# Gate and up products of a gated MLP as seven block products (Strassen), in a two-layer decoder step on one core

## The chip, the core and the metric

One NeuronCore of one Trainium2 chip runs one step of a two-layer decoder as a single program. The time is device microseconds of that core from the program's start to its end; lower is better. Before the change three runs took 2698.07, 2703.12 and 2711.36 us (median 2703.12).

The core has five engines with a queue of instructions each: TensorE (PE, matrix products into PSUM; its weight loads are shown apart as PEld), VectorE (DVE), ScalarE (ACT), GpSimd (POOL) and SyncE (SP, which here only issues DMA transfers). Each works its queue in order and waits for semaphores that others raise.

## The reference

A trunk of two layers handles a prompt of 1024 tokens and 8 sample tokens (1032 in all, rows of 1024 numbers). Each layer has a mixer (convolution and attention in layer 0, matrix memory and pooling in layer 1) and a gated MLP with D_FF = 2816. The change is in the MLP:

```python
def conv_ffn(h, w_up, conv_w, conv_b, w_down, prev):
    z = h @ w_up
    g, u = jnp.split(z, [D_FF], axis=-1)
    g_c, new_prev = causal_dwconv(g, prev, conv_w)
    return (jax.nn.silu(g_c + conv_b) * u) @ w_down, new_prev
...
        hp = rms_norm(xp, norm_ffn[layer])
...
        f, fnew = conv_ffn(hp, w_up[layer], ffn_conv_w[layer], ffn_conv_b[layer], w_down[layer],
                           jnp.zeros((b, FFN_CONV_W - 1, D_FF), hp.dtype))
        xp = xp + f
```

`w_up` is 1024 x 5632 (2816 gate columns, then 2816 up columns), `w_down` 2816 x 1024. Everything is float32.

## The kernel before

Activations lie transposed: 128 rows on the partitions, the 1032 tokens along the free axis, eight such row blocks for 1024 numbers. A weight unit is 128 output rows by 1024 inputs, 512 KB.

**Products.** A float32 operand is split in two parts of a shorter type: the high part (a copy by ACT into float32r) and the rest (a subtraction by POOL or DVE). A product is then three: high by high, high weight by rest, rest by high. `passes` (L752) does these three for each third of the tokens: 344 columns, one PSUM bank. A unit has 8 input blocks x 3 banks x 3 = 72 instructions into one PSUM tile of three banks; there are two such tiles, `G[0]` and `G[1]`. Each instruction brings its weight load of 128 columns.

**The MLP before** (L1105 to L1147 on TensorE): the first two units (gate and up of row block 0) are done third by third, while DVE still norms the next third (`thirds_of`, L812). Then a hardware loop (`Fori`) runs ten times: gate and up of two row blocks (four units), then the down products of the two row blocks before (`down`): eight output tiles of 18 products each, which DVE adds to the residual in `XT` (L2101). The last two down units are done third by third again (`down_thirds`, L1105).

**The other engines.** SP and ACT bring the units from DRAM to `WRAW` (three buffers); ACT copies to `WHI` (L1301, L1633), POOL subtracts to `WLO` (L2354); a buffer is free when its products are done. ACT takes the gate tile out of PSUM (L1601), DVE convolves it (L1912 to L1917, five operations), ACT applies Silu (L1605), DVE multiplies by the up tile in PSUM (L2151), ACT and POOL split the result (L1610, L2471) into `HIDH` and `HIDL` for the down products.

**The norm in front** (`residual` on DVE, `project` on ACT, `projected` on POOL): for each third, TensorE sums squares and spreads the reciprocal root; DVE scales eight row blocks (`normed`, L1828), ACT makes the high part (L1344), DVE or POOL the rest (L1815, L2360). The order of all these calls is written out by hand in each engine's part.

## Time and profile before

| What | Value |
|---|---|
| timed runs | 2698.07, 2703.12, 2711.36 us |
| profiled execution, span | 2703.9 us |
| TensorE busy | 95% of the span, 16810 products |
| VectorE, ScalarE, GpSimd busy | 45%, 25%, 33% |
| MLP of layer 0, of layer 1 on the time line | about 703 to 1450 us, about 1920 to 2680 us |
| DRAM read, written | 261.27 MB, 20.07 MB |

How to read it: the engines overlap, so only the one that the others wait for sets the time, and that can be another one in each stage. How fast products follow each other is read from their starts. The page also gives the clock that TensorE was granted, as a share of full speed.

### The profile page before, as it was taken

The numbers are of one execution on the slowest core, as the hardware profiler recorded it, in microseconds if no ns is written. First come the engines' busy times: TensorE is split into PE (matmuls) and PEld (weight loads), VectorE is DVE, ScalarE is ACT, GpSimd is POOL, SyncE is SP. The second block draws the span as 40 slices with busy tenths as digits, with TensorE's granted clock in tenths as the row PEclk, the third lists the DMA queues.
The fourth block names the chain that finished last, engine by engine and source line by source line (L and its number), as shares of the span: only waits on it lengthen the run. The fifth ranks groups of instructions, "written<-read, shape, count | busy, mean of one in ns | idle before, by whom it ended". The sixth has DMA issues, their size and how long they took to land.

```text
span 2703.9 us, 41413 instructions
## 1 busy us (share of the span) xinstructions
PE 2565.5 (95%) x16810; PEld 2446.5 (90%) x16810; DVE 1224.8 (45%) x1491; ACT 670.0 (25%) x942; POOL 882.3 (33%) x554
## 2 busy tenths in 40 slices
PE   5989978999999999999998999879999999999996
PEld 4989954669999999999997999879999999999996
DVE  5989886442533333333336303162533333333335
ACT  4311144542321111111123222221321111111121
POOL 2766541002333333333332212242333333333330
PEclk9999978999999999999999999989999999999998
DMA  3887779983111111111111213312111111111111
GB/s 142 289 284 257 258 275 327 332 302 118 40 47 47 47 47 47 47 47 47 47 53 32 106 41 62 130 51 102 40 48 47 47 47 47 47 47 47 47 42 63
DMA packets 122774, 282.87 MB, mean 105 GB/s; under 512 B 20101, under 2 KB 24070, under 8 KB 122154
## 3 DMA queue, kind: packets, MB, share of 16 engines
q1 hardware_dynamic: 86218, 168.75, 17.6%
q10 hardware_dynamic: 36160, 111.61, 13.4%
q8 instruction: 71, 1.16, 0.2%
q0 software_dynamic: 288, 1.05, 0.1%
q14 instruction: 37, 0.30, 0.0%
HBM read 261.27 MB, written 20.07 MB: 104 GB/s over the span
## 4 chain that ended last, share of the span: by engine, by line
PE 76%; DVE 12%; DMA 3%; issue 3%; ACT 2%; SPq 1%; POOL 1%; POOLq 0%; DVEq 0%; ACTq 0%
PE G L756 64%; DVE KTMP L1884 3%; DVE XT L1867 2%; PE G L808 2%; DMA XT<-in_ck 2%; PE M L969 2%; PE G L846 2%; PE G L1116 1%; PE G L1010 1%; SPq L641 1%; PE G L1038 1%; PE M L1061 1%; DVE QT L1828 1%; DVE KT L1811 1%; DVE HLO L1815 1%
## 5 line engine op out<-in xcount | busy, mean ns | idle before, releaser
L756 PE MATMUL G<-HHI,WHI 128*128 128x344 f32 x3312 | 1064.5, 321 | 16.3 <-DVE XT L1941 9.1
L756 PE MATMUL G<-HLO,WHI 128*128 128x344 f32 x3312 | 1058.9, 320 | 0.0
L756 PE MATMUL G<-HHI,WLO 128*128 128x344 f32 x3312 | 1058.3, 320 | 0.0
L2354 POOL TENSOR_TENSOR WLO<-WRAW,WHI 128x1024 fp32r<-128x1024 f32 x192 | 464.4, 2424 | 1281.6 <-ACT WHI L1633 827.6
L756 PEld LDWEIGHTS G<-HHI,WHI 128*128 128x128 f32 x3312 | 624.5, 189 | 19.9 <-issue 19.0
L756 PEld LDWEIGHTS G<-HLO,WHI 128*128 128x128 f32 x3312 | 624.3, 189 | 0.3
L756 PEld LDWEIGHTS G<-HHI,WLO 128*128 128x128 f32 x3312 | 624.1, 188 | 0.0
L2101 DVE TENSOR_TENSOR XT<-XT,G 128x1032 f32<-128x1032 f32 x172 | 211.5, 1230 | 347.9 <-PE G L756 347.7
L756 PE MATMUL G<-HIDH,WLO 128*128 128x344 f32 x960 | 308.5, 321 | 0.0
L756 PE MATMUL G<-HIDH,WHI 128*128 128x344 f32 x960 | 307.1, 320 | 0.0
L756 PE MATMUL G<-HIDL,WHI 128*128 128x344 f32 x960 | 305.9, 319 | 0.0
L1633 ACT ACTIVATE WHI<-WRAW 128x1024 fp32r<-128x1024 f32 x108 | 112.2, 1055 | 490.4 <-PE G L756 490.4
L2397 POOL TENSOR_TENSOR XT<-XT,QB 128x1024 f32<-128x1024 f32 x64 | 154.4, 2421 | 97.0 <-DMA XT<-in_ck 89.5
L756 PEld LDWEIGHTS G<-HIDH,WLO 128*128 128x128 f32 x960 | 180.9, 188 | 0.0
L756 PEld LDWEIGHTS G<-HIDL,WHI 128*128 128x128 f32 x960 | 180.7, 188 | 0.0
L756 PEld LDWEIGHTS G<-HIDH,WHI 128*128 128x128 f32 x960 | 180.3, 188 | 0.0
L1884 DVE TENSOR_REDUCE KTMP<-XT 128x16 f32<-128x1024 f32 x128 | 151.0, 1215 | 9.1 <-POOL XT L2397 3.3
L1301 ACT ACTIVATE WHI<-WRAW 128x1024 fp32r<-128x1024 f32 x84 | 88.4, 1056 | 197.8 <-PE G L756 188.2
L1601 ACT ACTIVATE KT<-G 128x1032 f32<-128x1032 f32 x44 | 45.4, 1032 | 331.7 <-PE G L756 324.4
L1912 DVE TENSOR_SCALAR KT<-KT,FPB 128x1024 f32<-128x1024 f32 x22 | 16.6, 754 | 234.2 <-ACT KT L1601 234.2
L1912 DVE TENSOR_SCALAR VTOK<-KT,FPB 128x1024 f32<-128x1024 f32 x22 | 16.6, 754 | 231.5 <-ACT KT L1601 231.5
L2471 POOL TENSOR_TENSOR HIDL<-VTOK,HIDH 128x1032 fp32r<-128x1032 f32 x40 | 95.4, 2405 | 0.0
(332 smaller groups left out, 2762.0 us busy)
## 6 DMA issues: line engine op xcount, KB each, us to landing
WRAW<-in_w ACTq DMA_DIRECT2D x192, 512.0 KB, 3.6
XT<-in_ck SPq DMA_DIRECT2D x256, 256.0 KB, 4.7
HF<-in_cv SPq DMA_DIRECT2D x176, 256.0 KB, 4.7
XT<-in_cv SPq DMA_DIRECT2D x80, 256.0 KB, 4.5
XT<-in_xp SPq DMA_DIRECT2D x2, 4096.0 KB, 16.8
x_scr<-XT SPq DMA_DIRECT2D x1, 4128.0 KB, 12.2
XT<-x_scr SPq DMA_DIRECT2D x1, 4128.0 KB, 13.3
out_y<-XT SPq DMA_DIRECT2D x2, 1376.0 KB, 5.4
```

Source lines behind the costliest of these rows:

```text
L756: mm = pe.matmul(out[:, c], w, x[:, c * TC:(c + 1) * TC], start=first and n == 0, stop=last and n == 2)
L808: mm = pe.matmul(out[:, b], w, third(x[:, k], b), start=k == 0 and r == 0, stop=k == ND - 1 and r == 2)
L846: mm = pe.matmul(psum_tile(t + j)[:, bank], w, third(x[:, k], b), start=k == 0 and r == 0, stop=k == ND - 1 and r == 2)
L969: mm = pe.matmul(M1[j * VB_ROWS:(j + 1) * VB_ROWS, :], weights, VSLOT[value_home(g)][:, j], start=g % 8 == 0, stop=g % 8 == 7)
L1301: A(WHI[:, u % SLOTS], WRAW[:, u % SLOTS], ACT.Copy).then_inc(w_hi, 1)
L1633: A(WHI[:, v % SLOTS], WRAW[:, v % SLOTS], ACT.Copy).then_inc(w_hi, 1)
L1867: TT(ring, ring, row.rearrange("p (a f) -> p a f", a=1).to_broadcast([P, KD, NW * P]), ALU.mult).then_inc(kd_mul, 1)
L1884: nc.vector.tensor_reduce(KTMP[:, (g // 8) % 2, at:at + 2].rearrange("p g h -> p (g h)"), pages.rearrange("p g (h d) -> p (g h) d", d=HD), ...
L2101: free(TT(by3(XT[:, m]), by3(XT[:, m]), psum_tile(t + m), ALU.add), t + m)
L2354: TT(WLO[:, s], WRAW[:, s], WHI[:, s].bitcast(F32), ALU.subtract).then_inc(w_lo, 1)
L2397: TT(ring, ring, QB[:, b % 2:b % 2 + 1, :].to_broadcast([P, PG - KD, NW * P]), ALU.mult).then_inc(k_mul, 1)
L2471: TT(rest[:, jj], HR[jj], high[:, jj].bitcast(F32), ALU.subtract).then_inc(hid_lo, 1)
```

## The change

Gate and up of one row block are taken as a 2 x 2 block matrix (gate and up; first and second half of the 1024 inputs), the normed activations as another (halves of the inputs; two halves of each third of the tokens, 172 columns each). The 2 x 2 product is then formed from seven block products in place of eight (Winograd's form of Strassen's scheme), for row blocks 1 to 21 of each layer; block 0 stays as it was, third by third. What goes with it:

- **Operands.** Of each third DVE also makes four differences of activation blocks (`operand_adds`), which ACT and DVE or POOL split (`turned_to_high`, `operand_low`). Of each row block's weights DVE makes four sums (`weight_sum`), ACT seven high parts (`op_high`), POOL seven rests (`op_low`).
- **Products.** A block product (`product`) is 4 input blocks x 2 pieces x 3 = 24 instructions: 12 of 172 columns (half of the first third) and 12 of 2 x 172 (halves of the other two, one bank). It goes to one of four PSUM regions of two banks. The order is P1, P2, P5, P6, P3, P4, P7; P6 and P7 accumulate onto P1, P3 onto P5.
- **Results.** ACT copies four of the accumulated products to SBUF (`copy_product`), DVE adds the shared one (`combine`): two halves of the gate row, two of the up row. Convolution, Silu and gating follow per row block, with one buffer each.
- **Order.** All gate and up products of a layer come first. The gated rows go to DRAM (`hidden_rows`) and come back in pairs for the down products, which now stand behind one another. For them a fourth buffer of split weights is used. The loop is written out.
- Some semaphores are merged, some buffers are laid over others, and a table of the pooling weights is loaded later.

```diff
+ALPHA, BETA, GAMMA = (0, 3), 1, 2
+N_OPS = 7
+P1, P2, P5, P6, P3, P4, P7 = range(N_OPS)
+X_B11, X_T1, X_B21, X_B22, X_T2, X_T4, X_T3 = range(N_OPS)
+MOVES = (X_B11, X_B21, X_T1, X_T2, X_B22, X_T4, X_T3)
+HALF = TC // 2
+S1, S3, S2, S4 = range(4)
+HPAIRS = NF - 1
...
+            def mlp(layer):
+
+                sp.wait_ge(w_lo, U_D[layer])
+                raws_in(layer, 1)
+                sp.wait_ge(sq_psum, column_sums(2 * layer + 1, 2))
+                raws_in(layer, 2)
+                for p in range(1, NF):
+                    if p + 2 < NF:
+                        sp.wait_ge(op_lo_ready, product_count(layer, p, P7))
+                        raws_in(layer, p + 2)
+                    sp.wait_ge(hid_ready, layer * NF + p)
...
+                def product(i, k, starts, ends):
+
+                    x = MOVES[i]
...
+                    out = product_at(k)
+                    for c in range(4):
+                        at = slice(c * P, (c + 1) * P)
+                        for b in range(2):
+                            dst = out[:, 1:BANKS] if b else out[:, 0]
+                            xhi = by_halves(op_tail(x, 0)[:, c]) if b else op_hi(x, 0)[:, c]
+                            xlo = by_halves(op_tail(x, 1)[:, c]) if b else op_lo(x, 0)[:, c]
+                            for r, (w, v) in enumerate(((whi, xhi), (whi, xlo), (wlo, xhi))):
+                                mm = pe.matmul(dst, w[:, at], v, start=starts and c == 0 and r == 0,
+                                               stop=ends and c == 3 and r == 2, skip_group_check=True)
+                    mm.then_inc(product_done, 1)
...
+                def pair(p):
+
+                    alpha = ALPHA[p % 2]
...
+                    weights_ready(P1)
+                    if p > 2:
+                        pe.wait_ge(combined, sums_count(layer, p - 2, 3))
+                    product(P1, alpha, True, True)
+                    weights_ready(P2)
+                    if p == 1:
+                        for t in (td - 2, td - 1):
+                            pe.wait_ge(tile_free[t % 2], freed(t))
+                    else:
+                        pe.wait_ge(product_copied, copied_count(layer, p - 1, P4))
+                    product(P2, BETA, True, True)
+                    weights_ready(P5)
+                    if p == 1:
+                        pe.wait_ge(t_lo_dve, turned_low(layer, X_T1, 2))
+                    product(P5, GAMMA, True, True)
+                    weights_ready(P6)
+                    if p == 1:
+                        pe.wait_ge(t_lo_pool, turned_low(layer, X_T2, 2))
+                    pe.wait_ge(combined, sums_count(layer, p, 0))
+                    product(P6, alpha, False, True)
+                    weights_ready(P3)
+                    pe.wait_ge(product_copied, copied_count(layer, p, P5))
+                    product(P3, GAMMA, False, True)
+                    weights_ready(P4)
+                    if p == 1:
+                        pe.wait_ge(t_lo_dve, turned_low(layer, X_T4, 2))
+                    product(P4, BETA, True, True)
+                    weights_ready(P7)
+                    if p == 1:
+                        pe.wait_ge(t_lo_pool, turned_low(layer, X_T3, 2))
+                    pe.wait_ge(combined, sums_count(layer, p, 1))
+                    product(P7, alpha, False, True)
...
-                thirds_of(2 * layer + 1, [unit_tile(ub + r, tb + r) for r in range(2)])
-                for r in range(2, 4):
-                    plain_unit(ub + r, tb + r)
-                with pe.Fori(0, FI - 1) as i:
-                    for r in range(4):
-                        t = tb + 4 + r
-                        unit(ub + 4 + r, t, i * 6 + t // 2, i * 6 + (ub + 4 + r + 1))
-                    pe.wait_ge(w_lo, i * 6 + (ub + 10))
-                    down(tb + 8, ub + 8, lambda v: i * 6 + v, i * 2 + (layer * NF + 2))
-                pe.wait_ge(w_lo, ub + 6 * FI)
-                down_thirds(2 * layer + 2, tb + 12 * FI - 8, ub + 6 * FI - 2)
+                thirds_of(2 * layer + 1, [unit_tile(U_P[layer] + r, T_F[layer] + r) for r in range(2)])
+                for p in range(1, NF):
+                    pair(p)
+                pe.wait_ge(product_copied, copied_count(layer, NF - 1, P4))
+                for c in range(FI - 1):
+                    down(c)
+                down_thirds(2 * layer + 2, td + 8 * (FI - 1), ud + 2 * (FI - 1))
...
+            def op_high(layer, p, i):
+
+                if i in (P1, P2, P4):
+                    act.wait_ge(up_loaded[p % 2], 32 * up_loads(layer, p))
+                else:
+                    act.wait_ge(sums_ready, sums_count(layer, p, {P5: S1, P6: S2, P3: S4, P7: S3}[i]))
+                if p > 1:
+                    act.wait_ge(product_done, product_count(layer, p - 1, i))
+                else:
+                    act.wait_ge(tile_done, T_F[layer] + (2 if i >= 3 else 0))
+                A(op_weights(i, 0), op_source(p, i), ACT.Copy).then_inc(op_hi_ready, 1)
...
+                def copy_product(p, i):
+
+                    act.wait_ge(product_done, product_count(layer, p, i))
+                    if i == P2:
+                        act.wait_ge(conv_done, layer * NF + p)
+                        act.wait_ge(fout_ready, layer * NF + p)
+                        dst, src = token_half(GATE, 0), BETA
+                    elif i == P5:
+                        if p > 1:
+                            act.wait_ge(combined, sums_count(layer, p - 1, 3))
+                        dst, src = G5[:], GAMMA
+                    elif i == P3:
+                        dst, src = token_half(GATE, 1), GAMMA
+                    else:
+                        act.wait_ge(hid_out, 16 * (layer * NF + p))
+                        dst, src = token_half(HRB[:], 0), BETA
+                    A(dst, product_at(src), ACT.Copy).then_inc(product_copied, 1)
...
+                op_high(layer, 1, P6)
+                op_high(layer, 1, P3)
+                turned_to_high(layer, 8, 9)
+                silu(0)
+                op_high(layer, 1, P4)
...
+                    elif p > 1:
+                        op_high(layer, p + 1, P1)
+                        copy_product(p, P2)
+                        op_high(layer, p + 1, P2)
+                    else:
+                        copy_product(p, P2)
+                    copy_product(p, P5)
...
+                    if p == 1:
+                        turned_to_high(layer, 9, 12)
+                        op_high(layer, 1, P7)
+                        op_high(layer, 2, P1)
+                        op_high(layer, 2, P2)
+                    if more:
+                        for i in (P5, P6, P3, P4):
+                            if i in (P3, P4):
+                                copy_product(p, i)
+                            op_high(layer, p + 1, i)
+                        silu(p)
+                        op_high(layer, p + 1, P7)
...
+                    else:
+                        act.wait_ge(op_lo_ready, product_count(layer, p, P7))
+                        load(ud + 1)
+                        load(ud + 2)
+                        high(ud)
+                        copy_product(p, P3)
+                        hidden(0)
+                        copy_product(p, P4)
+                        high(ud + 1)
+                        high(ud + 2)
...
+            def operand_adds(n, b):
...
+                if b:
+                    dve.wait_ge(tile_done, T_F[layer])
+                dve.wait_ge(h_raw, (n * BANKS + b + 1) * ND)
+                first, second = (HNB[:].rearrange("p c (h t) -> p c h t", h=2)[:, :, h] for h in range(2))
+                for x, dst, one, other in ((X_T1, op_hi(X_T3, b, True), second[:, 0:4], first[:, 0:4]),
+                                           (X_T2, op_lo(X_T2, b, True), second[:, 4:8], op_hi(X_T3, b, True)),
+                                           (X_T4, op_lo(X_T4, b, True), first[:, 4:8], op_lo(X_T2, b, True)),
+                                           (X_T3, op_lo(X_T3, b, True), second[:, 4:8], second[:, 0:4])):
+                    TT(dst, one, other, ALU.subtract).then_inc(t_added, 1)
+                    dve.wait_ge(t_added, adds_count(layer, b, x))
...
-                later_thirds(n)
+                operand_adds(n, 0)
+                normed(n, 1, 0, 4)
+                invert(n, 2)
+                normed(n, 1, 4, ND)
+                operand_adds(n, 1)
+                weight_sum(layer, 1, S1)
+                weight_sum(layer, 1, S3)
+                operand_low(layer, X_T4, 0)
+                normed(n, 2)
+                operand_adds(n, 2)
+                operand_low(layer, X_T1, 0)
+                weight_sum(layer, 1, S2)
+                weight_sum(layer, 1, S4)
+                operand_low(layer, X_T4, 1)
+                operand_low(layer, X_T1, 1)
...
+                def gated(j):
+
+                    dve.wait_ge(silu_done, layer * NF + j + 1)
+                    if j:
+                        dve.wait_ge(combined, sums_count(layer, j, 3))
+                    else:
+                        dve.wait_ge(tile_free[(tp + 1) % 2], freed(tp + 1))
+                    TT(HRB[:], HRB[:], CCB[:], ALU.mult).then_inc(hid_ready, 1)
...
+                def combine(p, which):
+
+                    alpha = product_at(ALPHA[p % 2])
+                    if which < 2:
+                        dst = token_half(GATE, which)
+                        dve.wait_ge(product_copied, copied_count(layer, p, (P2, P3)[which]))
+                    else:
+                        dst = token_half(HRB[:], which - 2)
+                        dve.wait_ge(product_done, product_count(layer, p, P7))
+                        dve.wait_ge(product_copied, copied_count(layer, p, P4))
+                    TT(dst, alpha, G5[:] if which == 3 else dst, ALU.add).then_inc(combined, 1)
...
+                operand_low(layer, X_T1, 2)
+                conv_gate(0)
+                for p in range(1, NF):
+                    if p == 1:
+                        combine(1, 0)
+                        operand_low(layer, X_T4, 2)
+                        gated(0)
+                    else:
+                        combine(p - 1, 2)
+                        combine(p - 1, 3)
+                        gated(p - 1)
+                        combine(p, 0)
+                    if p + 1 < NF:
+                        for which in (S1, S3, S2, S4):
+                            weight_sum(layer, p + 1, which)
+                    combine(p, 1)
+                    conv_gate(p)
+                combine(NF - 1, 2)
+                combine(NF - 1, 3)
+                gated(NF - 1)
...
+                for b in range(BANKS):
+                    operand_low(layer, X_T3, b)
+                op_low(layer, 1, P7)
+                for p in range(1, NF):
+                    if p + 1 < NF:
+                        for i in (P1, P2, P5, P6, P3):
+                            op_low(layer, p + 1, i)
+                        states(p)
+                        for i in (P4, P7):
+                            op_low(layer, p + 1, i)
+                    else:
+                        low(ud)
+                        hidden(0)
+                        low(ud + 1)
+                        states(p)
+                        low(ud + 2)
+                for c in range(FI - 1):
+                    if c:
+                        low(ud + 2 * c + 2)
+                    low(ud + 2 * c + 3)
+                    hidden(c + 1)
+                low(ud + NF)
```

The engines' queues at three places, without times. TensorE in the middle of an MLP; a name before the arrow is the PSUM tile, behind it stand activations and weights. Before, the end of the second up unit in the loop and the start of the down products:

```order
L756 MATMUL G1<-HHI,WLO 128x344
L1143 REGISTER_ALU
L1126 ISA [waits w_lo]
L1129 REGISTER_ALU [waits hid_lo]
L756 MATMUL G0<-HIDH,WHI 128x344 [waits tile_free0]
L756 MATMUL G0<-HIDL,WHI 128x344
L756 MATMUL G0<-HIDH,WLO 128x344
```

Now, the end of P1 and the start of P2 of row block 2:

```order
L1374 MATMUL PS<-HI12,UWC 128x2x172
L1374 MATMUL PS<-LO12,UWC 128x2x172
L1374 MATMUL PS<-HI12,UWC 128x2x172
L1374 MATMUL PS<-HI0,UWC 128x172 [waits product_copied,op_lo_ready]
L1374 MATMUL PS<-LO0B,UWC 128x172
L1374 MATMUL PS<-HI0,UWC 128x172
```

Runs of products of 344 columns have become three of 172 and three of 2 x 172, with a wait at each block product.

VectorE in front of the MLP, between the second third of the norm and the third. Before:

```order
L1828 SCALAR_TENSOR_TENSOR QT<-XT,PRM,M1 128x344 [waits h_lo_dve]
L1828 SCALAR_TENSOR_TENSOR QT<-XT,PRM,M1 128x344 [waits h_lo_pool]
L1815 TENSOR_TENSOR HLO<-QT,HHI 128x344 [waits h_hi]
L1828 SCALAR_TENSOR_TENSOR QT<-XT,PRM,M0 128x344 [waits sq_psum]
L1828 SCALAR_TENSOR_TENSOR QT<-XT,PRM,M0 128x344
```

Now:

```order
L2205 SCALAR_TENSOR_TENSOR HNB<-XT,PRM,M1 128x344 [waits h_lo_dve] x2
L2189 TENSOR_TENSOR LO12<-HNB,HI12 128x2x172 [waits h_hi]
L2507 TENSOR_TENSOR HI12_raw<-HNB 128x4x172 [waits h_raw,tile_done]
L2507 TENSOR_TENSOR LO12_raw<-HNB,HI12_raw 128x4x172 [waits t_added]
L2507 TENSOR_TENSOR LO12_raw<-HNB,LO12_raw 128x4x172 [waits t_added]
L2507 TENSOR_TENSOR LO12_raw<-HNB 128x4x172 [waits t_added]
L2525 TENSOR_TENSOR UWC_raw<-WRAW 128x512 [waits tile_done,up_loaded1,t_added]
L2528 TENSOR_TENSOR WRAW<-WRAW 128x512 [waits sums_ready]
L2513 TENSOR_TENSOR LO0C<-LO0C_raw,HI0 128x688 [waits t_hi]
L2205 SCALAR_TENSOR_TENSOR HNB<-XT,PRM,M0 128x344 [waits h_lo_dve,sq_psum]
```

Seven operations stand between two thirds that followed each other directly.

ScalarE at row block 0, behind the last third. Before:

```order
L1601 ACTIVATE KT<-G0 128x1032 [waits tile_done]
L1301 ACTIVATE WHI<-WRAW 128x1024 [waits tile_done,w_loaded2]
L1287 DMA WRAW<-in_w 128x1024 [waits w_lo]
L1605 ACT_TABLE_LOAD
L1605 ACTIVATE KT<-KT,FPB 128x1032 [waits conv_done]
```

Now (`CCB` is the convolved gate row, `UWE` split weights, `GUP` the gate row that P6 waits for):

```order
L1922 ACTIVATE UWE<-WRAW 128x512 [waits tile_done,sums_ready] x2
L1934 ACTIVATE HI12<-LO12_raw 128x4x172 [waits t_added]
L1943 ACT_TABLE_LOAD
L1943 ACTIVATE CCB<-CCB,FPRM 128x1032 [waits conv_done]
L1922 ACTIVATE UWE<-WRAW 128x512 [waits tile_done,up_loaded1]
L1967 ACTIVATE GUP<-PS 128x3x172 [waits fout_ready,conv_done,product_done]
L1967 ACTIVATE G5<-PS 128x516 [waits product_done]
```

The copy of P2 of row block 1 (L1967 to `GUP`) stands behind the Silu of row block 0.

## Rows read from the trace of the kernel before

**Rows 1.** The page: its head, and the granted clock in 40 slices (tenths).
```profile
span 2703.9 us, 41413 instructions
...
PEclk9999978999999999999999999989999999999998
```

**Rows 2.** The page: the chain that ended last, by engine and by line.
```profile
PE 76%; DVE 12%; DMA 3%; issue 3%; ACT 2%; SPq 1%; POOL 1%; POOLq 0%; DVEq 0%; ACTq 0%
PE G L756 64%; DVE KTMP L1884 3%; DVE XT L1867 2%; PE G L808 2%; DMA XT<-in_ck 2%; PE M L969 2%; PE G L846 2%; PE G L1116 1%; PE G L1010 1%; SPq L641 1%; PE G L1038 1%; PE M L1061 1%; DVE QT L1828 1%; DVE KT L1811 1%; DVE HLO L1815 1%
```

**Rows 3.** Windows: PE, PEld, DVE, ACT, POOL busy (instructions), clock, DMA share, GB/s.
```profile
1000.00:1300.00 300.00, 300.00 (x1913) 300.00 (x1913) 108.56 (x90) 53.22 (x52) 90.79 (x62) 1.00 0.14 44
2000.00:2300.00 300.00, 300.00 (x1914) 300.00 (x1913) 107.40 (x89) 53.91 (x52) 94.60 (x66) 1.00 0.15 46
1437.50:1440.80 3.30, 2.91 (x10) 2.91 (x11) 0.00 (x0) 0.00 (x0) 2.67 (x2) 0.50 0.52 143
```

**Rows 4.** Time line, restart after the thirds: start us, us, engine, line, operation [idle before].
```profile
733.54 0.18 PEld L756 LDWEIGHTS G<-HHI,WHI 128*128 128x128 f32 x1 [0.99 <-issue]
733.57 0.40 PE L756 MATMUL G<-HHI,WHI 128*128 128x344 f32 x1 [0.73 <-ACT KT L1601]
733.65 0.19 PEld L756 LDWEIGHTS G<-HLO,WHI 128*128 128x128 f32 x1
733.81 0.32 PE L756 MATMUL G<-HLO,WHI 128*128 128x344 f32 x1
...
733.97 0.32 PE L756 MATMUL G<-HHI,WLO 128*128 128x344 f32 x1
```

**Rows 5.** Time line of the attention: score products of 128 and of 256 columns.
```profile
436.99 0.33 PE L1010 MATMUL G<-HHI,HLO 64*128 64x128 f32 x2
...
437.15 0.28 PE L1010 MATMUL G<-KLO,HLO 64*128 64x128 f32 x2
...
437.26 0.28 PE L1010 MATMUL G<-HHI,QLO 64*128 64x128 f32 x2
...
454.45 0.28 PE L1010 MATMUL G<-KLO,HLO 64*128 64x256 f32 x2
...
454.56 0.29 PE L1010 MATMUL G<-HHI,QLO 64*128 64x256 f32 x2
```

**Rows 6.** Time line in front of the MLP of layer 0: DVE's norm, TensorE's second third.
```profile
715.10 1.06 DVE L1828 SCALAR_TENSOR_TENSOR QT<-XT,PRM,M 128x344 f32<-128x344 f32 x2 [1.03 <-PE M L797]
716.23 0.52 DVE L1815 TENSOR_TENSOR HLO<-QT,HHI 128x344 fp32r<-128x344 f32 x1
...
728.30 0.52 DVE L1815 TENSOR_TENSOR HLO<-QT,HHI 128x344 fp32r<-128x344 f32 x1
...
716.80 0.43 PE L808 MATMUL G<-HHI,WHI 128*128 128x344 f32 x1 [0.24 <-DVE HLO L1815]
```

**Rows 7.** Time line of the first convolution, with POOL and the Silu.
```profile
733.56 0.75 DVE L1912 TENSOR_SCALAR KT<-KT,FPB 128x1024 f32<-128x1024 f32 x1 [4.74 <-ACT KT L1601]
...
734.46 2.40 POOL L2354 TENSOR_TENSOR WLO<-WRAW,WHI 128x1024 fp32r<-128x1024 f32 x1 [4.47 <-ACT WHI L1301]
734.62 3.32 DVE L1914 SCALAR_TENSOR_TENSOR KT<-KT,FPB 128x1024 f32<-128x1024 f32 x1
...
738.24 1.29 DVE L1917 SCALAR_TENSOR_TENSOR KT<-KT,FPB 128x1032 f32<-128x1032 f32 x1
739.57 1.16 ACT L1605 ACTIVATE KT<-KT,FPB 128x1032 f32<-128x1032 f32 x1 [3.89 <-DVE KT L1917]
```

**Rows 8.** Time line of TensorE at the end of the MLP of layer 0.
```profile
1433.93 0.32 PE L756 MATMUL G<-HIDH,WLO 128*128 128x344 f32 x1
1437.89 0.65 PE L1116 MATMUL G<-HHI,WHI 128*128 128x344 f32 x1 [3.64 <-POOL WLO L2354]
```

**Rows 9.** The page: POOL's weight rests (count, busy us, mean ns, idle before).
```profile
L2354 POOL TENSOR_TENSOR WLO<-WRAW,WHI 128x1024 fp32r<-128x1024 f32 x192 | 464.4, 2424 | 1281.6 <-ACT WHI L1633 827.6
```

773 lines of the change are left out of this document (475 added, 298 removed).

## The prediction

> **What bounds the kernel now.** I read the page's head, then its chain, then windows of the two gated MLPs, then the time line where they begin and end, TensorE and its weight loads first, the other engines after.
>
> The profiled execution spans 2703.9 us [rows 1]; the three timed runs have a median of 2703.1, so what lies around the span does not show, and a sum made against the execution stands against the median as it is. The chain that ended last is TensorE for 76%, and 64% is the one line L756, the products over whole tiles [rows 2]. The page's clock line reads 9 (so 90% or more) in most slices [rows 1].
>
> In the middle of either MLP TensorE has 1913 or 1914 products of 344 columns in 300 us at a granted clock of 1.00, its 2.4 GHz level: 156.8 ns each [rows 3]. No other engine is half busy there (DVE 108, ACT 53, POOL 91 of 300 us), so what the change is worth in this stage is the time of its products, plus the waits it makes at the two ends of the stage.
>
> How one product comes by its 156.8 ns is in the restart at 733.5 us [rows 4]. Each product has a weight load of its own. The first load starts at 733.54, the second at 733.65, so a load of 128 columns takes some 0.11 us; from then on the loads start with the products (733.81, 733.97), that is, the next weights go in beside the product that runs, and one load only is ahead. A 344-column product is longer than that load and hides it. What a short one does stands in the attention: pairs of 128-column products of the same number type (two heads on two halves of the rows, started together) follow at 437.15 and 437.26, 0.11 us apart, and pairs of 256 columns at 454.45 and 454.56, also 0.11 us [rows 5]. Twice the columns take the same time: below some 256 columns the load sets the pace.
>
> **The products.** A row block of gate and up took two units of 72 products: 144 x 156.8 ns = 22.58 us. Now, for 21 of 22 blocks in a layer, seven block products of 24 instructions each: 84 of 172 columns and 84 of 344. In columns this is 7/8 of before. In time, by [rows 4, 5], the 172-column ones cost 0.110 us each and not half of 0.157: 84 x (0.110 + 0.157) = 22.4 us. Saved: 0.17 us a block, 42 blocks, 7 us. The bounds: 0.078 us per short product if its load hid altogether (19.8 us a block, 118 us saved), 0.125 us if the 14 ns by which 156.8 exceeds 344 columns at 2.4 GHz came on top of the load (1.1 us a block lost, 46 us). I take 0.110, the row nearest in width and of the same type.
>
> The Trainium skill, page "TensorE: Matmul & The Clock Gate", section "Back-to-back issue gap", gives about 81 ns for each product in a stream of load and product pairs at 128 columns. This trace has 110 ns there [rows 5], and the measurement decides; by the page's figure a 172-column product would cost about 0.10 us (estimate, the page's 81 ns and 44 columns more), and the blocks would give back some 45 us.
>
> **Beside the products, in the middle.** For each block DVE gets four weight sums (512 elements) and four combinations (516) in place of one of its two multiplications out of PSUM; ACT seven copies of 512 and four PSUM copies in place of two whole units; POOL seven rests of 512 in place of two of 1024. By size from [rows 6, 7, 9] (344 elements 0.52 us on DVE, 1032 1.29 us; POOL 1024 in 2.42 us; ACT 1032 in 1.16): DVE 8 x 0.7 + 1.3 + 6.0 (the convolution, 733.56 to 739.53) = 13 us, ACT 8 us, POOL 7 x 1.2 = 8.5 us and the state copies as before, of 22.4. TensorE covers all of it if each wait comes in time. The tightest is P6, which accumulates on P1's bank and waits for the first combination: copy 0.6 and addition 0.7 behind P2, against P5's 3.2 us: 1.9 us to spare. Behind the addition for P7 DVE runs the convolution, two combinations and the gating before it is back for that of P6: 0.6 + 0.7 + 6.0 + 1.4 + 1.3 + 0.7 = 10.7 us after P3, of 16 us. So I put nothing on it. The unrolled code and the 23 MB more a layer through DRAM I also put at nothing: the stage moves 44 GB/s and holds the DMA engines for 14% [rows 3]; if either starved TensorE, it would show as waits of P1.
>
> **The front of each MLP: a loss.** The first block is still computed in thirds of the tokens, and DVE, which norms the third that TensorE takes next, is given new work between the thirds. Before, DVE began the second third at 715.10, TensorE could begin at 716.80, and DVE was through with the last at 728.8 while TensorE had thirds until 732.8 [rows 4, 6]. Now:
> - Between the first and the second third stand four subtractions of 688 elements (0.9 us by size), 3.7 us. DVE had a wait of 1.0 us there (before 715.10), and up to 2 us more come free because a whole unit's rest on POOL no longer falls there. So 0.7 to 2.7 us: +1.7.
> - Between the second and the third stand four more, two weight sums and one rest: 3.7 + 1.4 + 0.9 = 6.0 us. DVE is 2 to 3.3 us ahead of TensorE there and needs 1.7 us from its first norm to TensorE's first product (715.10 to 716.80). A two-input operation of DVE does not run beside one of POOL: at 734.62 the 1024-element operation takes 3.32 us and ends 1.1 us after POOL's, at 738.24 a longer one takes 1.29 [rows 7]. POOL has 3 us of new rests in this place. So 4.4 to 8.7 us: +7.
> - Behind the last third DVE has four subtractions, four rests and two sums (8.7 us), then the convolution of block 0 (6.0), and ACT puts the Silu of block 0 (1.2), a weight copy and the copy of P2 (0.6 each) ahead of DVE's first combination (0.7), for which P6 waits. That is 17.8 us against P1, P2 and P5 (9.6 us) and the 2 to 3 us by which DVE is ahead: 5.2 us, up to 10 with POOL's rests on the same port: +7.
> - P7 of block 1 waits for the second combination, behind two sums for which POOL must first work off three rests of operands and three of weights (9 us from the copy of P5): 2 to 4 us: +2.5.
> - One or two of these are as long as the gap at the end of an MLP, after which the clock was granted at 0.50, its 1.2 GHz level, for 3.4 us [rows 3]: 1.5 to 3.2 us, +2.5. The wait that ended at 733.57 (0.7 us) goes.
>
> Together +20 us (13 to 28), and twice: +40. Whether DVE hides more of it is the largest choice here; no other work covers it, since TensorE is the one that waits.
>
> **From products to down products: a loss.** The down products begin when POOL has the first two units' rests and those of both reloaded rows. It must do two of 2.42 us (the rows) and one (the second unit) after ACT's copies behind P3 and P4, so ends 2.5 us after P7 at best, 7 with the convolution of the last block on the same port and a clock that falls: +4.5, twice +9.
>
> **The end of each MLP: a gain.** Before, the last two down units' weights were split only when the down products ahead of them were done; TensorE sat from 1433.93 to 1437.89 [rows 8], and again in the second layer. Now a fourth buffer lets ACT and POOL split a pair during the pair before. That is 3.8 us, and 1.6 of the 3.4 us at half clock behind it: -5.4, twice -11.
>
> **Sum.** 2703.9 - 7 + 40 + 9 - 11 = 2735 us. With the low ends of the waits 2718, with the high ones 2756.
>
> **Rivals.**
> *Loads hide (chance 0.07).* If a short product cost half a long one, a block would take 84 x (0.078 + 0.157) = 19.8 us, 118 us less for both layers, and with the waits above the time is about 2625 us: faster. At 0.10 us it would be 21.6 us a block, 41 us less, and 2701 us. For it: in [rows 4] a load runs wholly beside a product. Against: it takes 0.11 us and only one is ahead. It decides from a short product under 0.10 us.
> *The front is absorbed (0.18).* If DVE's new work ran faster than by size or beside POOL, the sum without the front is 2695, and with up to half of it 2716 us: no change that can be told. For it: DVE idles more than half of the MLP. Against: not in this place.
> *The shared port sets the pace (0.13).* POOL's 8.5 us and DVE's two-input operations (sums 2.8, gating 1.3, the convolution's 2.9) exclude each other as at 734.62 [rows 7]: 15.5 us of 22.4. It fits, but P6 and P7 have 1.9 us to spare; where a combination comes later than that, each us costs 42. At 1 to 3 us a block: 2777 to 2861 us.
> *As forecast (0.62):* 2718 to 2756 us.
>
> **How the numbers follow.** 0.5% (13.5 us) is about what a measurement can tell from no change here. Faster by more: the first rival and the edge of the second, 0.10. Within: most of the second and the low edge of the forecast, 0.20. Slower: 0.70. The range 2690 to 2775 leaves out most of the first rival and the third.
>
> **What would show it.** Right: 172-column products 0.11 us apart at full clock; a block every 22.4 us; TensorE idle between the thirds, before P6 of block 1 and before the first down products, released by DVE, ACT and POOL; no idle time at the last down products. Wrong: short products 0.08 us apart, or idle time before P6 and P7 in every block.

## The result

The changed kernel takes 2754.98 us (median of four runs, 2749.29 to 2759.64), the kernel before 2705.56 in its four: a ratio of 1.0184, 95% interval 1.0159 to 1.021. That is 49.4 us more, where 32 were forecast (2735); the time lies inside the range of 2690 to 2775, at the upper edge of the likeliest case (2718 to 2756). The sign came out as worked, and so did the gain at the end of each MLP; the products gave back nothing where 7 us were forecast, and the front and the turn to the down products cost more than forecast.

### The profile page after: what moved, and what is told of

It reads as the page before. It is cut to its first block and busy times, and to the rows that moved or that the text cites. A ratio compares the mean times of both kernels' runs of the same rounds, so it can differ in the third digit from the quotient of the medians.

```text
span 2757.9 us, 43477 instructions
## 1 busy us (share of the span) xinstructions
PE 2593.0 (94%) x17818; PEld 2472.8 (90%) x17818; DVE 1540.3 (56%) x1863; ACT 827.6 (30%) x1304; POOL 1107.7 (40%) x752
## 5 line engine op out<-in xcount | busy, mean ns | idle before, releaser
L1007 PE MATMUL G<-HHI,WHI 128*128 128x344 f32 x2496 | 725.9, 323 | 17.7 <-POOL WLO L2816 7.9
L1007 PE MATMUL G<-HHI,WLO 128*128 128x344 f32 x2016 | 648.2, 322 | 0.0
L1374 PE MATMUL PS<-HI,UWE 128*128 128x344 f32 (+1 forms) x2688 | 556.9, 300 | 8.9 <-DVE GUP L2606 5.3
L1007 PE MATMUL G<-HLO,WHI 128*128 128x344 f32 x1536 | 493.2, 321 | 0.0
L2816 POOL TENSOR_TENSOR WLO<-WRAW,WHI 128x1024 fp32r<-128x1024 f32 x94 | 232.4, 2481 | 559.3 <-ACT WHI L1611 559.3
L1374 PEld LDWEIGHTS PS<-HI,UWE 128*128 128x128 f32 x2688 | 442.2, 192 | 10.0 <-issue 10.0
L1374 PE MATMUL PS<-HI,UWC 128*128 128x172 f32 x2016 | 417.5, 299 | 5.6 <-DVE LO L2513 4.2
L2478 DVE TENSOR_TENSOR XT<-XT,G 128x1032 f32<-128x1032 f32 x172 | 211.4, 1229 | 346.5 <-PE G L1007 346.3
L1007 PEld LDWEIGHTS G<-HHI,WLO 128*128 128x128 f32 x2016 | 382.6, 190 | 0.0
L1374 PEld LDWEIGHTS PS<-HI,UWC 128*128 128x128 f32 x2016 | 330.3, 191 | 6.6 <-POOL UWE L2894 4.7
L1007 PEld LDWEIGHTS G<-HLO,WHI 128*128 128x128 f32 x1536 | 291.3, 190 | 0.3
```

Source lines behind the costliest of these rows:

```text
L1007: mm = pe.matmul(out[:, c], w, x[:, c * TC:(c + 1) * TC], start=first and n == 0, stop=last and n == 2)
L1374: mm = pe.matmul(dst, w[:, at], v, start=starts and c == 0 and r == 0, stop=ends and c == 3 and r == 2, skip_group_check=True)
L2478: free(TT(by3(XT[:, m]), by3(XT[:, m]), psum_tile(t + m), ALU.add), t + m)
L2816: TT(lo, WRAW[:, raw_slot(u)], hi.bitcast(F32), ALU.subtract).then_inc(w_lo, 1)
```

## The profile after

The head of the page, and the granted clock in 40 slices, as [rows 1]:

```profile
span 2757.9 us, 43477 instructions
...
PEclk9999978999899999999999999979999999999998
```

The span is 54.0 us longer. In the clock line the eleventh slice, where the MLP of layer 0 begins, now reads 8 and was 9.

The products first. TensorE's time line in the middle of the MLP of layer 0, and the first product of row blocks 3 and 21 (start, us, engine, line, operation; "x2" joins two rows):

```profile
802.95 0.24 PE L1374 MATMUL PS<-HI,UWC 128*128 128x172 f32 x1
...
900.08 0.46 PE L1374 MATMUL PS<-HI,UWC 128*128 128x172 f32 x2
900.38 0.32 PE L1374 MATMUL PS<-LO,UWC 128*128 128x344 f32 x1
900.54 0.40 PE L1374 MATMUL PS<-HI,UWC 128*128 128x344 f32 x2
900.78 0.27 PE L1374 MATMUL PS<-LO0A,UWC 128*128 128x172 f32 x1
900.89 0.46 PE L1374 MATMUL PS<-HI,UWC 128*128 128x172 f32 x2
...
1210.10 0.24 PE L1374 MATMUL PS<-HI,UWC 128*128 128x172 f32 x1
```

From 802.95 to 1210.10 are 18 row blocks: 22.62 us each. The pattern repeats every 0.81 us (900.08 to 900.89), three short and three long products: 0.27 us for one of each. Before, the loop ran from 733.57 [rows 4] to 1433.93 [rows 8] with 4464 products, 0.1569 us each, 22.60 us for 144. One eighth of the columns is gone, and the row block takes as long as it did.

Windows of the same kernel (PE, PEld, DVE, ACT, POOL busy and instructions, clock, DMA share, GB/s): the middle, the front of the first MLP, and two stretches at half clock; they answer to [rows 3]:

```profile
900.00:1000.00 100.00, 100.00 (x745) 100.00 (x744) 57.80 (x61) 33.15 (x53) 46.24 (x43) 1.00 0.25 78
715.00:781.00 66.00, 51.75 (x287) 50.37 (x286) 58.90 (x63) 30.38 (x51) 45.37 (x34) 0.82 0.13 40
732.60:739.40 6.80, 5.69 (x20) 5.69 (x21) 6.01 (x12) 5.02 (x11) 4.30 (x5) 0.50 0.00 0
1237.80:1241.20 3.40, 3.40 (x14) 3.40 (x13) 3.30 (x4) 2.11 (x2) 3.40 (x3) 0.50 0.55 159
```

In the middle TensorE never pauses, and no other engine is at 60%: no wait is hidden in the 22.62 us. At the front it works 51.75 of 66 us, DVE 58.9, and the mean clock is 0.82. The same 66 us of the kernel before:

```profile
715.00:781.00 66.00, 65.03 (x418) 64.67 (x417) 33.47 (x43) 23.64 (x32) 29.69 (x29) 1.00 0.15 43
```

From the first product of the first third to the end of row block 1, in layer 0 and layer 1; first the changed kernel, then, behind the dots, the kernel before:

```profile
701.51:780.27 78.76, 60.97 (x339) 59.31 (x338) 68.23 (x78) 33.42 (x59) 50.04 (x37) 0.83 0.15 47
1948.67:2026.52 77.85, 58.07 (x339) 55.74 (x338) 67.01 (x78) 33.41 (x58) 50.04 (x37) 0.87 0.15 48
...
703.09:756.17 53.08, 49.50 (x314) 47.81 (x313) 35.06 (x50) 21.74 (x34) 22.99 (x23) 1.00 0.17 50
1919.93:1973.79 53.86, 50.52 (x314) 49.19 (x313) 35.05 (x50) 21.74 (x34) 22.99 (x23) 0.97 0.16 50
```

So TensorE sits idle 14.2 us more in layer 0 (17.79 against 3.58) and 16.4 more in layer 1 (19.78 against 3.34), and it is busy 11.5 and 7.6 us longer over the same work.

Where TensorE waits at the front: its time line, only the products with more than 1 us of idle time ahead of them (in brackets: how long, and who ended it):

```profile
705.67 0.66 PE L1060 MATMUL G<-HI,UPW 128*128 128x344 f32 x1 [3.53 <-POOL LO0A L2822]
717.85 0.43 PE L1060 MATMUL G<-HI,UPW 128*128 128x344 f32 x1 [1.56 <-DVE LO L2189]
733.71 0.66 PE L1060 MATMUL G<-HI,UPW 128*128 128x344 f32 x1 [5.83 <-DVE LO L2189]
...
753.23 0.48 PE L1374 MATMUL PS<-HI,UWC 128*128 128x172 f32 x1 [2.11 <-DVE LO L2513]
760.00 0.48 PE L1374 MATMUL PS<-HI,UWE 128*128 128x172 f32 x1 [1.79 <-POOL UWE L2894]
774.13 0.48 PE L1374 MATMUL PS<-HI,UWE 128*128 128x172 f32 x1 [2.65 <-DVE GUP L2606]
```

They are, in order, a wait inside the first third (2.2 us in the kernel before), the second third, the last third, and P5, P6 and P7 of row block 1. The one at 760.00 names GpSimd, whose weight rest ended at that moment, but that rest is of P4's weights; what P6 waits for is the combination that DVE ended within 0.15 us of it.

And why DVE is late: its time line between the second third and the last, and the third difference behind the last (`HNB`, the normed third; 688 elements each):

```profile
723.37 0.87 DVE L2507 TENSOR_TENSOR HI_raw<-HNB 128x688 f32<-128x688 f32 x1
724.28 1.48 DVE L2507 TENSOR_TENSOR LO_raw<-HNB,HI_raw 128x688 f32<-128x688 f32 x1
725.79 1.85 DVE L2507 TENSOR_TENSOR LO_raw<-HNB,LO_raw 128x688 f32<-128x688 f32 x1
727.67 2.19 DVE L2507 TENSOR_TENSOR LO_raw<-HNB 128x688 f32<-128x688 f32 x1
...
732.02 1.05 DVE L2205 SCALAR_TENSOR_TENSOR HNB<-XT,PRM,M 128x344 f32<-128x344 f32 x2
...
741.66 2.23 DVE L2507 TENSOR_TENSOR LO_raw<-HNB,LO_raw 128x688 f32<-128x688 f32 x1
```

One such difference takes 0.87 us alone and up to 2.23 beside GpSimd. DVE begins the last third at 732.02; before, it was through with it at 728.82 [rows 6].

The two ends of the down products, TensorE's time line, as [rows 8]:

```profile
1232.57 0.31 PE L1374 MATMUL PS<-HI,UWE 128*128 128x344 f32 x1
1236.85 0.55 PE L1007 MATMUL G<-HHI,WHI 128*128 128x344 f32 x2 [3.98 <-POOL WLO L2816]
...
1464.81 0.32 PE L1007 MATMUL G<-HHI,UPW 128*128 128x344 f32 x1
1464.97 0.32 PE L1444 MATMUL G<-HHI,WHI 128*128 128x344 f32 x1
```

A wait of 4 us has come in at the turn; the one in front of the last two units is gone (0.16 us from start to start).

## The experiments

The runs of before beside them have medians from 2703.8 to 2705.3 us. A difference from the changed kernel is taken from its median above, 2754.98; one of a few us is not told apart from none.

**e1_alternate: short and long products in turn.** Is the 0.27 us a matter of three short ones in a row?

```
-                        for b in range(2):
-                            for r, (w, v) in enumerate(((whi, xhi), (whi, xlo), (wlo, xhi))):
+                        for r, (w, lo) in enumerate(((whi, 0), (whi, 1), (wlo, 0))):
+                            for b in range(2):
```

> The changed kernel with the products of each input block in alternating order (172 columns, 344, 172, 344, ...) in place of three of 172 and three of 344; every product and wait stays. In the profile of the changed kernel the three short and three long products of an input block take 0.803 us together: the first short one is followed after 0.078 us, the other two after 0.111 and 0.110, the first long one after 0.190, the others after 0.157; weight loads start 0.11 us apart among short products. Theory A (a load of 128 columns takes 0.11 us, the next one starts with the product in front, and a product may start some 0.08 us after its own load has started; three short ones in a row therefore wait for loads, while a long one leaves its load time to spare): a short and a long one in turn take 0.08 + 0.157 = 0.236 us, a row block 19.9 us in place of 22.6, 42 blocks some 114 us less: about 2640 us, faster than the kernel before, if no other engine takes over. Theory B (as in the prediction: each short product costs its load of 0.110 us wherever it stands): no change, 22.4 to 22.6 us a block and 2755 us. Theory C (another engine: VectorE with GpSimd on one port): the block falls only to 20.5 to 22 us and TensorE waits for combinations before P6 and P7 in every block: 2665 to 2730 us.

Measured: 2755.32 us, ratio 1.0195 (1.0176 to 1.0213). TensorE's time line, short and long in turn ("x2": a short one and the long one behind it):

```profile
900.06 0.43 PE L1373 MATMUL PS<-HI,UWE 128*128 128x172 f32 x2
900.33 0.24 PE L1373 MATMUL PS<-LO0A,UWE 128*128 128x172 f32 x1
900.41 0.35 PE L1373 MATMUL PS<-LO,UWE 128*128 128x344 f32 x1
900.59 0.43 PE L1373 MATMUL PS<-HI,UWE 128*128 128x172 f32 x2
```

The long one starts 0.08 us behind the short one, as theory A had it, but the next short one only 0.18 to 0.19 behind that: the pair takes 0.27 us again, a block 22.63. Theory A falls, and C with it. A start recorded 0.08 us behind a short product is not time gained; what counts is the sum over a pattern, and that is 0.11 + 0.157 in either order.

**e2_short_half: the short products cut to 86 columns.**

```
+                                if b == 0 and (c or r):
+                                    dst, v = out[:, 0, 0:86], v[:, 0:86]
```

> The changed kernel in which 11 of 12 products of 172 columns in each block product take only the first 86 columns; the other 86 columns of those products are left out. If the short products are paced by their weight loads (theories A and B), half the columns change nothing in the two of three that follow a load, and the one behind a long product is bound by 0.08 us from its load: a block stays within 0.1 us of 22.62 us, and the time within 5 us of 2755. If columns set their time (72 ns at 2.4 GHz for 172, 36 for 86), 77 products a block lose 36 ns, 2.8 us a block, 116 us in all: about 2639 us.

Measured: 2761.03 us, ratio 1.0217 (1.0193 to 1.0242); a block takes 22.63 us. The time line:

```profile
900.34 0.32 PE L1376 MATMUL PS<-LO,UWE 128*128 128x344 f32 x1
900.50 0.40 PE L1376 MATMUL PS<-HI,UWE 128*128 128x344 f32 x2
900.74 0.24 PE L1376 MATMUL PS<-LO0C,UWE 128*128 128x86 f32 x1
900.80 0.52 PE L1376 MATMUL PS<-HI,UWE 128*128 128x86 f32 x2
901.15 0.32 PE L1376 MATMUL PS<-LO,UWE 128*128 128x344 f32 x1
```

900.34 to 901.15 (the same product of the next input block) is 0.81 us as before. Half the columns save nothing: the columns do not set the pace of a short product.

**e3_operands_narrow: the front without its new operand work.**

```
-                    TT(dst, one, other, ALU.subtract).then_inc(t_added, 1)
+                    TT(dst[:, :, 0:8], one[:, :, 0:8], other[:, :, 0:8], ALU.subtract).then_inc(t_added, 1)
```

and the same for the high parts and rests of these operands.

> The changed kernel in which the four operand differences of each third, their high parts and their rests take 8 of 172 columns per block (the rest is left out), and the products that used them read normed operands instead; all waits and the order stay. It takes away nearly all new operand work of VectorE (12 differences and 6 rests of 688 elements, 0.9 to 2.2 us each), ScalarE and GpSimd in front of each MLP, but not the weight sums. Theory: the front loss (12.0 us in the thirds and 13.7 us in row block 1 of layer 0; 10.8 and 13.2 in layer 1) is VectorE's operand work with GpSimd's on the same port; without it the thirds lose 0 to 2 us, row block 1 keeps 3 to 6 us (the convolution and Silu ahead of the first combination, the weight sums), and the half clock behind the waits goes: 19 us less a layer, about 2717 us (2708 to 2727). Rival: the front loss comes from weights (raw loads on SyncE's queue, weight rests) or from the clock by itself: the time stays within 10 us of 2755.

Measured: 2718.48 us, ratio 1.0047 (1.003 to 1.0064): 36.5 us less than the changed kernel, 38 foretold. What TensorE still waits for from 690 to 800 us (waits: who, for whom, us in total, times, longest):

```profile
PE G L1060 <- POOL LO0A L2822: 3.5, 1, 3.5
PE G L1060 <- DVE LO L2189: 2.7, 2, 2.4
PE PS L1374 <- POOL UWE L2894: 0.6, 1, 0.6
```

The first wait, in the first third, is in the changed kernel too. Row block 1 takes 23.4 us (36.3 in the changed kernel), and the clock from 715 to 781 us is 0.97 in place of 0.82. So the operand work costs 37 us of the 49, and most of the half clock with it: the low clock comes with the waits and is not a cause of its own. The thirds still take 35.6 us in layer 0, where they took 30.5; behind the 3.5 us and the 2.4 us of wait stand 3.4 us at 0.50 each. That part was not followed up.

**e4_turn: the second down unit split ahead of the reloaded rows.**

```
                         high(ud)
+                        high(ud + 1)
                         copy_product(p, P3)
                         hidden(0)
                         copy_product(p, P4)
-                        high(ud + 1)
...
                         low(ud)
+                        low(ud + 1)
                         hidden(0)
-                        low(ud + 1)
```

> The changed kernel with the second down unit split ahead of the reloaded gated rows, on ScalarE (before the copy of P3 of the last block) and on GpSimd (before the two row rests of 2.4 us). Theory: TensorE waits 4.1 us at the turn from products to down products because GpSimd does 2 x 2.4 and 3.3 us of rests after the rows arrive at 1227.6 us, though it is idle from 1224.5 to 1228.7; with the unit in that gap the rows are ready at about 1233.5 us against 1232.7: the wait falls to 0.5 to 1.5 us and the 3.4 us at half clock behind it (1.7 us lost) may go: 3 to 5 us a layer, 2745 to 2749 us. Rival: the unit's load is not there in time, and GpSimd holds the rows up behind it: the wait stays or grows by up to 2 us a layer, 2755 to 2759 us.

Measured: 2754.70 us, ratio 1.0184 (1.0166 to 1.0203): nothing. TensorE's two waits there, and DVE's last convolution:

```profile
1232.33 0.55 PE L1007 MATMUL G<-HHI,WHI 128*128 128x344 f32 x2 [1.72 <-POOL HHI L2948]
1240.63 0.42 PE L1007 MATMUL G<-HHI,WHI 128*128 128x344 f32 x1 [2.42 <-DVE XT L2478]
```

```profile
1229.81 3.35 DVE L2291 SCALAR_TENSOR_TENSOR CCB<-GUP,FPRM,CCB 128x1024 f32<-128x1024 f32 x1
1233.45 3.45 DVE L2294 SCALAR_TENSOR_TENSOR CCB<-GUP,FPRM,CCB 128x1032 f32<-128x1032 f32 x1
1239.36 1.22 DVE L2478 TENSOR_TENSOR XT<-XT,G 128x1032 f32<-128x1032 f32 x1
```

The first wait falls from 4.0 to 1.7 us, as expected; a new one of 2.4 us stands before the third down tile, whose PSUM tile DVE frees (L2478) only behind the last convolution, and that runs at 3.4 us an operation beside GpSimd's rests (1.29 alone, [rows 7]). Both engines hold the turn: easing GpSimd alone gave nothing. Easing DVE alone was not tried.

**e5_no_short: no 172-column product.** The first third is taken in the ordinary way, the other two by the seven products:

```
+                def plain(k, weights, c0, starts, ends):
+                    whi, wlo = weights
+                    for c in range(4):
+                        at = slice(c * P, (c + 1) * P)
+                        xhi, xlo = normed_hi(2 * layer + 1, 0, c0 + c), normed_lo(2 * layer + 1, 0, c0 + c)
+                        for r, (w, v) in enumerate(((whi, xhi), (whi, xlo), (wlo, xhi))):
+                            mm = pe.matmul(by_halves(first_third(k)), w[:, at], v, start=starts and c == 0 and r == 0,
+                                           stop=ends and c == 3 and r == 2, skip_group_check=True)
...
-                    product(P1, alpha, True, True)
+                    product(P1, alpha, True, True, (alpha, gate_first, 0, True, False))
```

(the second gate part and a lower right one stand with P5, the lower left one with P6; no operand differences for the first third).

> The changed kernel without any 172-column product: the first third of the tokens (344 columns) is taken in the ordinary way, 48 products of 344 columns a row block (gate and up, 8 input blocks, 3 parts), from the plain weights and one more split weight block (the lower left one), and only the other two thirds go through the seven block products (84 products of 2 x 172). Nothing of the computation is left out. The operand differences of the first third go, the combinations shrink from 516 to 344 elements. Theory (short products cost a whole weight load of 0.110 us, in any order: 84 x 0.110 = 9.2 us a block for that third): 48 x 0.157 = 7.5 us, a block 132 x 0.1568 = 20.7 us in place of 22.62, 42 blocks 81 us less; and VectorE loses four differences and two rests in front of each MLP (5 us or more), so 5 to 9 us a layer less there: about 2660 us (2645 to 2680), faster than the kernel before. Rival 1 (a block is held at 22.6 us by something else, VectorE and GpSimd on one port): blocks of 22 us or more, with waits before P6 and P7 in each, 2730 to 2755 us. Rival 2 (the front gets worse, since one more weight block is to be split there and GpSimd is late): blocks of 20.7 us, but the front some 5 us a layer longer: 2680 to 2700 us.

Measured: 2684.95 us, ratio 0.993 (0.9911 to 0.995): 70 us less than the changed kernel and 0.7% faster than the kernel before. TensorE's time line, first products of row blocks 3 and 21, and the turn:

```profile
792.32 0.32 PE L1400 MATMUL PS<-HI,UWC 128*128 128x344 f32 x1
...
1166.84 0.32 PE L1400 MATMUL PS<-HI,UWC 128*128 128x344 f32 x1
...
1197.02 0.91 PE L1025 MATMUL G<-HHI,WHI 128*128 128x344 f32 x2 [9.22 <-POOL WLO L2863]
```

18 blocks in 374.5 us are 20.81 each, 0.1576 us a product: 1.81 us less on each of 42 blocks, 76 us. So the seven products do save, once no product is shorter than its load, and products of 2 x 172 columns cost about what those of 344 in one piece do (0.1576 and 0.1569 us). The thirds in front shrink too, 42.4 to 37.7 us. The expected 2660 was missed at a place that it didn't name: the first rows are reloaded over operands of the first third, which are now in use up to P6, and the wait at the turn grew from 4.0 to 9.2 us.

**e6_silu_later: the Silu of row block 0 behind the copies of P2 and P5.**

```
-                silu(0)
                 op_high(layer, 1, P4)
...
                     copy_product(p, P5)
                     if p == 1:
+                        silu(0)
```

> The changed kernel with the Silu of row block 0 on ScalarE moved behind the copies of P2 and P5 of row block 1 (it stood ahead of them). Theory of the prediction's fourth item (P6 of block 1 waits for VectorE's first combination, which waits for the copy of P2 behind the Silu): Silu and table load leave 1.2 to 1.8 us between the end of the convolution and the copy, so P6 of block 1 starts 1 to 2 us earlier; but the combination for P7 behind the weight sums is late by itself (3.0 us of wait), and GpSimd's rests come no earlier, so most of it returns there: 0 to 3 us in all for both layers, 2752 to 2755 us. Rival: it is all gained, with the half clock behind that wait: 6 to 8 us, 2747 to 2749 us.

Measured: 2758.50 us, ratio 1.0199 (1.018 to 1.0218). P5 with the wait for P6 behind it takes 6.17 us in place of 6.77, but P4 with the wait for P7 9.17 in place of 6.04: row block 1 is 0.6 us longer in layer 0 and 2.5 in layer 1. The wait moves to P7, as the first theory said. In the traces it comes back larger; the 3.5 us between the two medians are too few to tell.

**e7_pool_rests: GpSimd's operand rests at the front cut to 8 columns.**

```
-                TT(op_lo(x, b), t_raw(x, b), op_hi(x, b).bitcast(F32), ALU.subtract).then_inc(t_lo_pool, 1)
+                TT(op_lo(x, b)[:, :, 0:8], t_raw(x, b)[:, :, 0:8], op_hi(x, b).bitcast(F32)[:, :, 0:8], ALU.subtract).then_inc(t_lo_pool, 1)
```

> The changed kernel in which only GpSimd's six rests of operands in front of each MLP (T2 and T3, 128x688, 1.9 to 2.4 us each beside VectorE) take 8 of 172 columns per block; the rest of them is left out and the products P6, P4 of block 1 and later that read T2 and T3 read a normed operand instead. VectorE's own differences and rests stay whole. Theory (GpSimd and VectorE exclude each other, so each us of these rests is a us that VectorE loses): the differences behind the second third, 1.48, 1.85 and 2.19 us in the changed kernel, come near 0.88 where they stand beside these rests; VectorE is through 3 to 5 us earlier by P6, and GpSimd's weight rests for P7's sums come 4 to 6 us earlier: front 5 to 9 us a layer shorter, 2737 to 2745 us. Rival (VectorE's own amount sets the front and GpSimd's rests lie beside it): within 4 us of 2755.

Measured: 2738.33 us, ratio 1.013 (1.0115 to 1.0146), 16.7 us less. DVE's time line:

```profile
727.57 1.84 DVE L2507 TENSOR_TENSOR LO_raw<-HNB,LO_raw 128x688 f32<-128x688 f32 x1
729.44 0.87 DVE L2507 TENSOR_TENSOR LO_raw<-HNB 128x688 f32<-128x688 f32 x1
...
742.11 0.87 DVE L2507 TENSOR_TENSOR LO_raw<-HNB,LO_raw 128x688 f32<-128x688 f32 x1
```

The fourth difference behind the second third falls from 2.19 to 0.87 us, the third behind the last from 2.23 to 0.87, without any change on DVE; the one at 727.57 stays at 1.84, for GpSimd's weight rest (1.91 us) is still beside it. Row block 1 takes 29.1 us in place of 36.3 and 35.8: the waits at P5 and P7 are gone, P6 waits 3.8 us for a weight rest of GpSimd. The wait before the last third stays, 5.7 us. The run takes away two things together, the exclusion and GpSimd's own time, behind which its weight rests now come earlier; it does not divide the 16.7 us between them. The Trainium skill, page "SBUF — State Buffer", section "Who interferes with whom", says that issue order decides which of the two engines blocks; these pairs agree: in the changed kernel GpSimd's rests began first, at 726.86 and 740.86 us, and DVE's two operations ended 0.7 us behind them.

**e8_last_block and e9_p3_early: two waits taken out of the kernel without short products.** In the last row block all ordinary products stand by the end of P2, the rows are reloaded then, and the second unit is split as in e4; in e9 P3 of row block 1 is also copied and combined before the weight sums of row block 2:

```
-                sp.wait_ge(product_done, product_count(layer, NF - 1, P6))
+                sp.wait_ge(product_done, product_count(layer, NF - 1, P2))
...
                         op_high(layer, 1, P7)
+                        copy_product(1, P3)
                         lower_high(layer, 2)
...
                         gated(0)
+                        combine(1, 1)
```

> The kernel without 172-column products, in which the last row block of each layer takes all ordinary products of the first third by the end of P2 (they stood up to P6), so that the first reloaded rows may overwrite the operands of the first third after P2 and not after P6; the second down unit is split ahead of the rows' rests, as in the run on the turn. Nothing is left out. In the kernel without short products TensorE waits 9.5 us between the last product and the first down product, and 10.2 us there are at half clock, since the rows are reloaded only after P6. Theory: reloaded after P2 the rows are there some 2 us before the last product ends, GpSimd needs 7 us for three rests from then or earlier: the wait falls to 3 to 6 us and the half clock with it: 4 to 7 us a layer, 2671 to 2677 us. Rival (as in the run on the turn: what is gained at the first down product is waited for at the third, behind VectorE's last convolution): 0 to 2 us a layer, 2681 to 2685 us.

> The same kernel as the last one, and in row block 1 of each layer ScalarE copies P3 and VectorE makes the second combination before the weight work of row block 2 (it stood behind four weight sums, for which VectorE waits for GpSimd's rests: 4.4 us of wait before P7 of block 1, and 6.8 us at half clock after it). Nothing is left out. Theory: P7 of block 1 starts as soon as P4 is done and T3's rests are there: 4 to 6 us a layer less than the last run, 2660 to 2668 us. Rival: block 2's weights, now later on all three engines, are waited for at P1, P5 or P6 of block 2: the same time as the last run within 2 us.

Measured: e8 2678.79 us, ratio 0.9913 (0.9899 to 0.9926); e9 2668.53 us, ratio 0.9878 (0.9857 to 0.9899). The window of e9 at the front (columns as above), and its first down product:

```profile
715.00:781.00 66.00, 54.05 (x315) 52.01 (x314) 55.98 (x60) 31.42 (x57) 47.99 (x37) 0.95 0.14 45
```

```profile
1190.36 0.91 PE L1025 MATMUL G<-HHI,WHI 128*128 128x344 f32 x2 [4.63 <-POOL HHI L3008]
```

In e8 the wait at the turn halves, 9.2 to 4.6 us, and 1.6 us come back at P7 of the last block, which waits for DVE's second combination: 6 us, between the two theories, and hardly clear of noise (the intervals of e5 and e8 overlap). In e9 row block 1 takes 28.8 us (34.7 in e5), row block 2 two us more than in e5, and the clock at the front is 0.95: 10 us. This kernel beats both: 35 us less than the kernel before in the same runs (2703.83).

## Why the prediction was right, and where it was off

*Products, -7 forecast, +1 measured* (42 x 0.02 us, from 22.60 to 22.62). The step held: a short product costs 0.11 us, whatever its width and place (e1, e2), and where none is left the stage gets 1.8 us a block faster (e5). The 0.17 us a block that I kept as a gain were rounding: short and long together take 0.2693 us where I had 0.267, which is 0.19 us in 84 pairs. That this is the time of the load, and not some other floor under each product with its load, is argued from two loads that start 0.11 us apart [rows 4]; all loads of these products have 128 columns, and no run had shorter ones. The rival that the loads hide is refuted. The Trainium skill's 81 ns ("TensorE: Matmul & The Clock Gate", "Back-to-back issue gap") would have given back some 45 us here, by the prediction's estimate; the changed kernel and both runs have 110.

*Front, +40 forecast, +49.6 measured.* From the first product of the first third to the first behind the thirds it is 42.4 us in layer 0 (701.51 to 743.95) where it was 30.5 (703.09 to 733.57), and 42.1 in layer 1 where it was 31.3: +12.0 and +10.8. Row block 1 takes 36.3 and 35.8 us in place of 22.6: +13.7 and +13.2. In layer 0 the waits came where the items put them, and one more at P5: 1.6 us before the second third (1.7 forecast), 5.8 before the last (7), 2.1 + 1.8 before P5 and P6 (7, at P6), 2.65 before P7 (2.5). Over both layers TensorE sits idle 30.6 us more than before, where 35 were put down (18.2 a layer, less the 0.7 that went). **The step that failed is its last item, the half clock at 2.5 us a layer.** TensorE is busy 19.0 us longer over the same work in the two layers (11.5 and 7.6 [windows above]), where 5 were put down. In layer 0 six stretches at 0.50 stand from 705 to 781 us, 27 us in all; in one of them [windows above] 20 long products take 5.69 us, where 3.1 would do at 157 ns. I let one or two waits bring the lower level, as the one at the end of the MLP did; here one stretch stands at the end of each of the six waits of 1.6 to 5.8 us, or just behind it. Not all of it adds to the time: in layer 1 the second third ran at full clock, the wait before the last third was 7.04 us in place of 5.8, and the thirds took as long. Half clock ahead of that wait is paid out of the wait. e3 shows waits and clock together: with the operand work gone, 36.5 us go and the clock is 0.97.

The cause of the waits stands as argued: the new operand work (e3; DVE ends most of the waits), and of it GpSimd's rests with 16.7 us, by the exclusion and by GpSimd's own time together (e7). The rival that the front is absorbed is refuted. The rival that the port sets the pace of every block is too: 22.62 us with TensorE never idle.

*Turn, +9 forecast, +12.5 measured.* 4.1 us of wait in each layer, and the down products behind it (1236.85 to 1464.81, 1440) take 228.0 us where 225.9 would do, among it 3.4 us at half clock. That it is GpSimd alone was wrong: e4 eased it and DVE's last convolution held the third tile instead.

*End, -11 forecast, -10.7 measured.* From the last product of L756 to that of the last two units' thirds it was 19.4 us (1433.93 to 1453.32), and is 14.2 (1464.81 to 1478.98); 5.2 and 5.5 us.

The sum of the four is 52.4 of the 54.0 us between the two spans; the rest lies outside the MLPs and was not followed up. No term came out lower than forecast: the errors add up, and the time lies 1 us inside the likeliest case.

## What to carry to other kernels

A scheme that saves multiplications by cutting operands into smaller pieces saves nothing where a product gets shorter than its weight load: here 172 and even 86 columns cost 0.11 us, what a load of 128 columns takes. Apply it only to the part of the columns that still fills a product longer than its load. A wait in front of the bounding engine has to be priced with the clock that it loses afterwards, and work given to two engines that exclude each other has to be priced as one queue.

## What was not expected

- A start in the time line is not a price: in e1 the long product's recorded start came 0.08 us behind the short one's, and the pair still took 0.27. Only the period of a repeating pattern told the cost.
- In layer 0, waits as short as 1.6 to 2.7 us, a few us of work apart, were each followed by 3.4 to 6.8 us at 0.50 in the front of the MLP, where the kernel before has a clock of 1.00 over the same 66 us. What TensorE lost by working slowly (11.5 us) came near to the waits (14.2 us).
- The length of a wait does not settle it: behind the 1.56 us before the second third 3.4 us at 0.50 stand in layer 0 (from 718.95 us), and none behind the 1.55 us at the same place in layer 1 (1965.38). In the kernel before, 2.16 us in the first third were followed by 3.4 us at 0.50 in layer 1 (from 1925.5 us) and by none in layer 0.
